# Weight loads split into two column halves in an eight-core encoder block

## The diff under test

A helper issues a weight matrix as two transfers, the first for columns 0 to 511 and the second for columns 512 to 1023, each with a dependency key of its own. Eight of the matrices go through it (w_qk, w_rg, w_ro, w_mr, w_aq, w_ag, w_ao, w_ma); w_kv, w_akd, w_av and w_o are left as they were. Matmuls wait for the half that holds their column block, those of w_qk for both.

```diff
+    def load_w(name, dst, src_ap, ncol=1024):
+        hc = ncol // 2
+        for hf in range(2):
+            S.dma("pool", lambda e, hf=hf: e.dma_start(out=dst[:, :, hc * hf:hc * (hf + 1)],
+                                                        in_=src_ap[:, :, hc * hf:hc * (hf + 1)]),
+                  writes=[(name, hf)])
...
-        S.dma("pool", lambda e: e.dma_start(out=w_qk, in_=win_v[:, :, 0:1024]), writes=["w_qk"])
+        load_w("w_qk", w_qk, win_v[:, :, 0:1024])
...
-                            start=(k == 0), stop=(k == 7)), reads=["w_qk"], writes=[("psqk", h % 2)], banks=[qb_])
+                            start=(k == 0), stop=(k == 7)), reads=[("w_qk", 0), ("w_qk", 1)], writes=[("psqk", h % 2)], banks=[qb_])
...
-        S.dma("pool", lambda e: e.dma_start(out=w_rg, in_=win_v[:, :, C_RG:C_RG + 1024]), writes=["w_rg"])
-        S.dma("pool", lambda e: e.dma_start(out=w_ro, in_=wro_v), writes=["w_ro"])
-        S.dma("pool", lambda e: e.dma_start(out=w_mr, in_=win_v[:, :, C_MR:C_MR + 1024]), writes=["w_mr"])
+        load_w("w_rg", w_rg, win_v[:, :, C_RG:C_RG + 1024])
+        load_w("w_ro", w_ro, wro_v)
+        load_w("w_mr", w_mr, win_v[:, :, C_MR:C_MR + 1024])
...
-                        start=(k == 0), stop=(k == 7)), reads=[wkey], writes=[("psg", bank)], banks=[bank])
+                        start=(k == 0), stop=(k == 7)), reads=[(wkey, m // 4)], writes=[("psg", bank)], banks=[bank])
...
-                        start=(m == 0), stop=(m == 7)), reads=[("gT", m), "w_ro"], writes=[("psy", by)], banks=[by])
+                        start=(m == 0), stop=(m == 7)), reads=[("gT", m), ("w_ro", j // 4)], writes=[("psy", by)], banks=[by])
...
-                        start=(k == 0), stop=(k == 7)), reads=["w_mr"], writes=[("psm", bm)], banks=[bm])
+                        start=(k == 0), stop=(k == 7)), reads=[("w_mr", j // 4)], writes=[("psm", bm)], banks=[bm])
...
-        S.dma("pool", lambda e: e.dma_start(out=w_aq, in_=win_v[:, :, C_AQ:C_AQ + 1024]), writes=["w_aq"])
+        load_w("w_aq", w_aq, win_v[:, :, C_AQ:C_AQ + 1024])
...
-                       False, ["w_aq"])
+                       False, [("w_aq", m // 4)])
```

More of the change, by code:

```diff
@@ L995, in build @@
         tmpm = [A(190 + 2 * j, 1024, BF16) for j in range(2)]
-        S.dma("pool", lambda e: e.dma_start(out=w_ag, in_=win_v[:, :, C_AG:C_AG + 1024]), writes=["w_ag"])
-        S.dma("pool", lambda e: e.dma_start(out=w_ao, in_=wao_v), writes=["w_ao"])
-        S.dma("pool", lambda e: e.dma_start(out=w_ma, in_=win_v[:, :, C_MA:C_MA + 1024]), writes=["w_ma"])
+        load_w("w_ag", w_ag, win_v[:, :, C_AG:C_AG + 1024])
+        load_w("w_ao", w_ao, wao_v)
+        load_w("w_ma", w_ma, win_v[:, :, C_MA:C_MA + 1024])
         w_o = A(112, 16384, BF16, "p (k c) -> p k c", k=8)
@@ L1008, in s3c_block @@
                         banks[bank][:], lhsT=w_ag[:, k, 128 * m:128 * (m + 1)], rhs=hT_own[:, k, tsl],
-                        start=(k == 0), stop=(k == 7)), reads=["w_ag"], writes=[("psg", bank)], banks=[bank])
+                        start=(k == 0), stop=(k == 7)), reads=[("w_ag", m // 4)], writes=[("psg", bank)], banks=[bank])
                 S.op("act", lambda e, m=m, bank=bank: e.activation(out=sgb3[m % 2], in_=banks[bank][:], func=AF.Silu),
@@ L1019, in s3c_block @@
                         banks[by][:], lhsT=w_ao[:, m, 128 * j:128 * (j + 1)], rhs=gT3[:, m, :],
-                        start=(m == 0), stop=(m == 7)), reads=[("gT3", m), "w_ao"], writes=[("psy", by)], banks=[by])
+                        start=(m == 0), stop=(m == 7)), reads=[("gT3", m), ("w_ao", j // 4)], writes=[("psy", by)], banks=[by])
                 for k in range(8):
@@ L1023, in s3c_block @@
                         banks[bm][:], lhsT=w_ma[:, k, 128 * j:128 * (j + 1)], rhs=hT_own[:, k, tsl],
-                        start=(k == 0), stop=(k == 7)), reads=["w_ma"], writes=[("psm", bm)], banks=[bm])
+                        start=(k == 0), stop=(k == 7)), reads=[("w_ma", j // 4)], writes=[("psm", bm)], banks=[bm])
                 S.op("act", lambda e, j=j, bm=bm: e.activation(out=sigb3[j % 2], in_=banks[bm][:], func=AF.Sigmoid),
```

## The program it belongs to

```python
h = rmsnorm(x, norm_g)                               # x: (1, 16384, 1024)
rq, rk, rv, rg, aq, ak, av, ag, mr, ma = split(h @ w_in)     # w_in: (1024, 7680)
y_r = (silu(rg) * group_norm(bidir_retention(rq, rk, rv))) @ w_ret_o
y_a = (silu(ag) * window_attention(rmsnorm(aq), rmsnorm(ak), av)) @ w_attn_o
merged = sigmoid(mr) * y_r + sigmoid(ma) * y_a
out = x + merged @ w_out
```

## Baseline

| | |
|---|---|
| runs, lowest and highest | 1882.94 and 2087.36 us |
| median of the 2 runs | 1985.15 us |
| profiled execution, its own time | 1886.97 us |
| span of its slowest core | 1885.4 us (the eight: 1855.9 to 1885.4) |
| TensorE busy | 1561.3 us, 83% |
| TensorE's weight loads | 836.3 us, 44% |
| ScalarE, VectorE, GpSimd busy | 49%, 38%, 12% |
| the chain that ended last | TensorE 69%, DMA 9%, VectorE 8%, ScalarE 7% |
| `arena<-w_in` transfers in that chain | 7% |

### Profiler output for the unedited kernel

The page is one execution under the profiler, slowest core; times in us unless marked ns, Lnnn a source line. Parts: engine busy times, 40 slices in busy tenths (PEclk is TensorE's granted clock), DMA queues, the critical chain, the costliest instruction groups (busy, mean ns, idle before and its releaser), DMA issues.

```text
span 1885.4 us, 31344 instructions; the slowest of 8 cores (1855.9 to 1885.4 us)
## 1 busy us (share of the span) xinstructions
PE 1561.3 (83%) x9730; PEld 836.3 (44%) x9856; DVE 713.8 (38%) x1382; ACT 931.6 (49%) x1919; POOL 232.1 (12%) x282
## 2 busy tenths in 40 slices
PE   1999999999999998367764999487769989589998
PEld 0445555555555554045551444233346666234443
DVE  2344444444443433556650111022257777211123
ACT  2566665656565655733331222176678877322210
POOL 0011010101010110011112111100000000134410
PEclk9999999999999999587886999799865555599999
DMA  7223232323232320200008000700000000640036
GB/s 162 90 91 113 90 110 82 112 81 110 87 104 90 102 90 24 44 1 1 1 1 134 1 1 1 78 1 1 1 10 2 2 2 2 98 81 1 1 110 247
DMA packets 44113, 111.23 MB, mean 59 GB/s; under 512 B 11568, under 2 KB 12848, under 8 KB 43952
## 3 DMA queue, kind: packets, MB, share of 16 engines
q1 hardware_dynamic: 23904, 85.56, 13.6%
q0 software_dynamic: 20048, 23.66, 8.6%
HBM read 124.48 MB, written 8.39 MB: 70 GB/s over the span
## 4 chain that ended last, share of the span: by engine, by line
PE 69%; DMA 9%; DVE 8%; ACT 7%; issue 5%; POOL 1%; DVEq 0%; ACTq 0%; POOLq 0%; SPq 0%
PE ps_all L418 25%; DMA arena<-w_in 7%; PE ps_all L466 5%; PE ps_all L828 4%; PE ps_all L959 3%; PE ps_all L396 3%; PE ps_all L615 3%; PE ps_all L1022 3%; PE ps_all L779 3%; PE ps_all L775 3%; PE ps_all L1018 3%; DVE arena L941 3%; DVE arena L585 2%; PE ps_all L1007 2%; PE ps_all L760 2%
## 5 line engine op out<-in xcount | busy, mean ns | idle before, releaser
L418 PE MATMUL ps_all<-arena 128*128 128x512 bf16 x2118 | 487.2, 381 | 18.9 <-DMA arena<-w_in 15.0
L418 PEld LDWEIGHTS ps_all<-arena 128*128 128x128 bf16 x2176 | 209.2, 99 | 246.0 <-issue 22.4
L383 DVE SCALAR_TENSOR_TENSOR arena<-arena 128x1024 bf16<-128x1024 f32 x128 | 165.1, 1290 | 110.2 <-POOL arena L380 110.2
L400 ACT ACTIVATE arena<-ps_all 128x1024 bf16<-128x1024 bf16 x128 | 130.9, 1023 | 135.7 <-PE ps_all L396 135.6
L435 DVE TENSOR_TENSOR arena<-ps_all,arena 128x512 bf16<-128x512 f32 x112 | 77.5, 692 | 231.1 <-PE ps_all L458 216.4
L959 PE MATMUL ps_all<-arena 128*64 128x128 bf16 x768 | 127.7, 306 | 32.4 <-DVE arena L941 26.1
L380 POOL TENSOR_TENSOR arena<-arena 128x1 f32<-128x1 f32 x128 | 70.2, 549 | 651.9 <-DVE arena L377 651.9
L828 PE MATMUL ps_all<-arena 128*128 128x512 bf16 (+1 forms) x439 | 104.4, 383 | 51.9 <-DMA arena<-w_in 22.2
L941 DVE TENSOR_TENSOR arena<-arena 128x384 bf16<-128x384 f32 x256 | 131.7, 555 | 20.9 <-DVE arena L973 18.1
L375 ACT ACTIVATE arena<-arena 128x1024 bf16<-128x1024 f32 x128 | 134.0, 1047 | 9.0 <-DMA arena<-x 8.9
L963 PE MATMUL ps_all<-arena 128*64 128x128 bf16 x768 | 130.7, 311 | 0.0
(11 more groups left out here) (146 smaller groups left out, 2276.1 us busy)
## 6 DMA issues: line engine op xcount, KB each, us to landing
arena<-x SPq DMA_DIRECT2D x144, 512.0 KB, 3.5
arena<-w_in POOLq DMA_DIRECT2D x6, 2048.0 KB, 19.9
out<-arena SPq DMA_DIRECT2D x16, 512.0 KB, 3.8
arena<-w_in POOLq DMA_DIRECT2D x1, 3072.0 KB, 38.1
arena<-w_ret_o POOLq DMA_DIRECT2D x1, 2048.0 KB, 30.4
arena<-w_attn_o POOLq DMA_DIRECT2D x1, 2048.0 KB, 29.6
arena<-w_out POOLq DMA_DIRECT2D x1, 2048.0 KB, 48.7
arena<-w_in POOLq DMA_DIRECT2D x8, 128.0 KB, 19.6
```

Of the source, the lines that this page charges most:

```text
L383: S.op("dve", lambda e: e.scalar_tensor_tensor(out=hn[s % NHN], in0=xb, scalar=rstd[:, s % 4:s % 4 + 1], in1=g_tile, op0=ALU.mult, op1=ALU ...
L400: S.op("act", lambda e: e.activation(out=dst, in_=tp_bf, func=AF.Copy), reads=[("ps", PS_TP)], writes=keys)
L418: S.op("pe", lambda e, k=k, bank=bank, c0=c0: e.matmul(banks[bank][:], lhsT=src[:, k, :], rhs=w_kv[:, k, c0:c0 + 512], start=(k == 0), sto ...
```

## Measured

The kernel now needs 0.89% less time.

| | before | after |
|---|---|---|
| median of all runs | 1888.15 us (10 runs) | 1869.37 us (11 runs) |
| lowest run | 1878.95 us | 1866.63 us |
| ratio, 95% interval | | 0.9911 [0.9895, 0.9927] |
| profiled execution, its own time | 1886.97 us | 1867.95 us |
| span of its slowest core | 1885.4 us | 1866.4 us |

The change takes 0.9% off, about 16.8 us (1887 x 0.0089), against 12 forecast.

What follows compares the result with a forecast made beforehand. TensorE was taken to bound the kernel, held by weights just asked for. Gains of 5 + 3.5 + 3.5 = 12 us from 1883 to 1887 us gave 1872 us, between 1860 and 1886.

Steps and rivals of the forecast that it cites:

- The 65 us of first waits is not what can be had: First matmuls of three stages wait 22.3, 22.2 and 20.8 us for weights; only part of that was claimed gainable.
- In the gate stages the chain runs through the third load: Both gate stages: only earlier landing of the third load's first half counts; an earlier gate block lengthens the later wait.
- 5 us for the projection stage: Attention projection stage: one big load at its head, long work on the first four column blocks, so 5 us is kept.
- the landing of a first half: Split 2 MB loads: about 8 us start, about 11 more per 2 MB, so first half lands 5 to 6 us early.
- 3.5 us for each gate stage: Each gate stage: third load's first half at most 5.5 us earlier, less with costlier half-length rows; 3.5 us taken.
- The 2 us taken off for rows half as long: Gate stages: half-length rows probably cost more per byte, delaying later loads, so 3.5 us was taken instead of 5.5.
- Splitting w_qk, the load of the retention stage, brings nothing: Retention stage: the w_qk load is in none of the first-matmul waits, so its split should gain nothing.
- Sum 12 us: Whole kernel: 5 us in the projection stage plus 3.5 in each of two gate stages, 12 us less.
- The case to the other side: Half-width rows cost nearly as much as whole ones, three loads take some 10 us more, kernel takes about 1895 us.

## Looking back

### Why the prediction was right, and where a term was off

The main cause of the 0.9%: in three stages TensorE waited for weights that had just been asked for, and with halves the transfer that releases it lands earlier. The kernel that kept the halves but let matmuls wait for both took 1.0015 of the time before [0.9997, 1.0032], so the whole 0.9% (ratio 0.9911 [0.9895, 0.9927], some 16.8 us of 1887) comes from starting on the first half.

- **"The 65 us of first waits is not what can be had": right.** The three first waits were 22.3, 22.2 and 20.8 us and are now 14.1, 14.4 and 13.7; two waits behind them, for the third loads, grew from 4.5 and 4.7 us to 7.9 and 8.4.
- **In the gate stages the chain runs through the third load: right.** The forecast was that an earlier gate block only makes the later wait longer. With only the first two loads of these stages in halves, the first wait fell from 22.3 to 14.0 us, the second rose from 4.5 to 12.7, and the kernel took 1.0010 of the time before. With only the third load in halves it took 0.9928 [0.9893, 0.9962]. On average over the cores the third load's matrix, or the first half of it, landed after 41.6 us before and 36.9 after, in the second gate stage after 40.8 and 35.3, and what followed took 159.9 and 160.2 us, and 160.7 and 160.9: the stages gained what the landing gained.
- **5 us for the projection stage: too small, it measured 9.0.** Two things were off. The first is the landing of a first half, forecast 5 to 6 us ahead of the whole: it took 8 us as a fixed start and half of some 11 us for the rest. On average over the cores the half lands 6.6 us ahead in this stage (10.3 against 16.9) and 6.8 in the retention gate stage (10.3 against 17.1), which leaves some 3.5 us as the part that doesn't halve. The trace shows the same in part: in the 4 us around the first issues the DMA engines stand nearly idle (share 0.12), and then they run at 139 GB/s and more. The 8 us were the landing of a 32 KB transfer, the 19.9 us the median of six loads and not the first one's, and the 11 us came from landings each counted from its own issue; from a common start the whole matrices land 12.5 and 12.0 us apart. The second is the stage behind its first matmul, in which nothing was forecast to change: it took 160.3 us instead of 162.6. Other kernels with w_aq in halves took 159.8 and 159.0 there, others with it whole 161.1 and 161.3. The cause of these 2.3 us stays open.
- **3.5 us for each gate stage: somewhat small, they measured 4.5 and 5.3.** The third load's first half lands 4.7 and 5.5 us earlier. The 2 us taken off for rows half as long were not needed: the last of six halves landed 1.1 and 0.6 us later than the last of three whole matrices, and whole matrices in another kernel landed as late as the halves did, so no such cost is shown.
- **Splitting w_qk, the load of the retention stage, brings nothing: consistent, but not tested by itself.** TensorE waits for it in neither trace.
- **Sum 12 us, measured 16.8 by the ratio.** Right in kind and sign, and inside the range. The three stages together gained 18.8 us on average over the cores; of the 6.8 us between that and the forecast the projection term carries 4.0.
- **The case to the other side, 1895 us because half-width rows cost nearly as much as whole ones, didn't come, and doesn't follow from its own terms.** With the three loads taking 10 us more, each of the six halves would take some 7 us ((33 + 10) / 6), and the third load's first half would land some 3 us later than the whole did, so 6 us lost in the two gate stages against nearly 5 gained in the projections: about the time before.

By the Trainium skill, "DMA: Bandwidth & Descriptors", section "Anatomy of one DMA — SWDGE (gpsimd) path", a transfer takes about 2 us plus its bytes over 436 GB/s, and that would be an estimate of 6.8 us for 2 MB. The trace doesn't agree for these loads, which turn float32 into bf16 on eight cores at once: 12.9 to 20.2 us for the first of a stage, over the eight cores of the kernel before, and the measurement decides.

### What to carry to other kernels

Where several loads are asked for in a row and the work needs the last of them, find which landing releases the chain and split that one: an earlier one in halves only moves the wait to a later place. With the change cut back to the loads that release a chain (w_aq and the third load of each gate stage) the kernel took 0.9869 [0.9837, 0.9901] of the time before, against 0.9911 [0.9895, 0.9927] with all in halves. And compare landings as averages over all cores: the same load landed up to 7 us apart on two cores of one execution, about as much as a half gains.

### What the runs showed of the hardware

- **A wait costs more than its length on TensorE.** After 7.9 us of idling before the merge gate, eight matmuls of 512 columns took 3.57 us at a granted clock of 0.50, and the next eight 2.68; with only 0.3 us of waiting at the same place they took 1.89 and 1.73 us at a granted clock of 1.00. The gate block starts at half clock in either kernel, so idle time spent in one piece ahead of it is cheaper than in two. Measured from the landing of the third load's first half, the gate stages took 160.2 and 160.9 us with all loads in halves, and 158.6 and 159.5 with only the third loads in halves. That is most of why the latter gained 6.0 and 7.3 us in its gate stages and the former 4.5 and 5.3; the rest is landings that differ by up to 0.6 us.
- **Loads in column halves cost the queue little, if anything.** The same bytes in rows half as long, in six transfers instead of three, had all landed 42.7 us after the first issue against 41.6, and 41.4 against 40.8 in the other gate stage (averages over the cores). Three whole loads in another kernel took 43.0 and 41.5, so the difference is within what executions differ by. GpSimd spent 0.9 us on each issue.
- **The same load lands at very different times on the eight cores.** In one execution of the kernel before, the first whole matrix of the retention gate stage landed 13.3 us after its issue on one core and 20.2 on another, and that of the attention gate stage after 12.9 to 19.0.
